# A hybrid decoder block on 8 cores: retention keys turned by TensorE instead of by a DMA transpose

**Profiler page.** How to read it: one execution, slowest core, us unless ns; L and a number is a source line. 1 busy time by engine, 2 the same in 40 slices (tenths; PEclk the granted TensorE clock), 3 DMA queues, 4 the chain that set the end, 5 groups by cost and what they waited for, 6 DMA issues and landing times.

```text
span 2052.4 us, 49580 instructions; the slowest of 8 cores (2036.6 to 2052.4 us)
## 1 busy us (share of the span) xinstructions
PE 1962.8 (96%) x16425; PEld 1378.1 (67%) x16556; DVE 1167.2 (57%) x1963; ACT 829.1 (40%) x1820; POOL 785.9 (38%) x1008
## 2 busy tenths in 40 slices
PE   6999999989999989999999998999999979999997
PEld 3556666657777778778778776888888834444443
DVE  4875666657776624444444445666656645555553
ACT  4544554545555532323323335666666601111111
POOL 4303444434343235545522232566663311122211
PEclk9999999999999999999999999999999989999999
DMA  9958888977778898787555537556665875554441
GB/s 172 200 94 186 171 196 188 193 176 191 178 172 161 150 199 220 216 224 198 155 155 152 132 121 255 167 181 183 186 183 163 272 262 179 185 180 164 175 164 72
DMA packets 343577, 368.00 MB, mean 179 GB/s; under 512 B 214816, under 2 KB 269216, under 8 KB 338464
## 3 DMA queue, kind: packets, MB, share of 16 engines
q1 hardware_dynamic: 327168, 331.26, 57.2%
q0 software_dynamic: 15296, 22.55, 8.0%
q10 hardware_dynamic: 864, 11.01, 1.6%
HBM read 210.87 MB, written 125.83 MB: 164 GB/s over the span
## 4 chain that ended last, share of the span: by engine, by line
PE 80%; DMA 8%; DVE 4%; issue 3%; ACT 2%; SPq 1%; POOL 1%; DVEq 0%; ACTq 0%; POOLq 0%
PE bank L1879 18%; PE bank L1548 13%; PE bank L1207 10%; PE bank L594 9%; PE bank L1200 8%; PE bank L588 7%; PE bank L1262 5%; DMA PTs<-P 3%; DMA u_s<-uo 2%; PE bank L396 2%; PE bank L406 2%; DMA xb<-xprev 1%; PE bank L686 1%; PE bank L692 1%; PE bank L720 1%
## 5 line engine op out<-in xcount | busy, mean ns | idle before, releaser
L1548 PE MATMUL bank<-hb,wu 128*128 128x256 bf16 x2560 | 303.5, 273 | 14.4 <-ACT u L1626 9.5
L1879 PE MATMUL bank<-wv,uc 128*128 128x512 bf16 x1255 | 282.8, 382 | 12.0 <-DVE f L1988 10.7
L1548 PEld LDWEIGHTS bank<-hb,wu 128*128 128x128 bf16 x2560 | 249.2, 98 | 48.7 <-issue 18.4
L594 PE MATMUL bank<-winA,xT 128*128 128x512 bf16 (+1 forms) x1225 | 245.5, 347 | 3.3
L1207 PE MATMUL bank<-xTg,wg 128*128 128x256 bf16 x2048 | 235.8, 274 | 3.6 <-DMA xTg<-xT_s 3.4
L1879 PEld LDWEIGHTS bank<-wv,uc 128*128 128x128 bf16 x1280 | 125.8, 98 | 164.3 <-issue 15.1
L1207 PEld LDWEIGHTS bank<-xTg,wg 128*128 128x128 bf16 x2048 | 200.9, 98 | 31.3 <-issue 4.0
L588 PE MATMUL bank<-xT,winA 128*128 128x128 bf16 x3336 | 202.4, 219 | 0.0
L588 PEld LDWEIGHTS bank<-xT,winA 128*128 128x128 bf16 x3336 | 189.1, 98 | 7.4
L594 PEld LDWEIGHTS bank<-winA,xT 128*128 128x128 bf16 x1288 | 114.5, 98 | 108.8 <-issue 3.3
L1410 POOL TENSOR_TENSOR mT<-t,t 128x512 bf16<-128x512 f32 x64 | 81.0, 1266 | 198.2 <-DVE t L1371 198.2
(11 more groups left out here) (141 smaller groups left out, 3356.8 us busy)
## 6 DMA issues: line engine op xcount, KB each, us to landing
u_s<-uo SPq DMA_DIRECT2D x128, 256.0 KB, 3.1
uT<-u_s SPq DMA_DIRECT2D x16, 2048.0 KB, 7.9
xin<-x SPq DMA_DIRECT2D x32, 512.0 KB, 4.9
xres<-x SPq DMA_DIRECT2D x32, 512.0 KB, 5.0
out<-xres SPq DMA_DIRECT2D x32, 512.0 KB, 3.5
cx<-out SPq DMA_DIRECT2D x16, 1024.0 KB, 6.4
out<-cx SPq DMA_DIRECT2D x32, 512.0 KB, 2.6
wv<-wv_s SPq DMA_DIRECT2D x14, 1024.0 KB, 15.0
```

The lines of the kernel that those rows point to most:

```text
L594: ins = pe.matmul(bank[b][:, off:off + n], lhsT=xT[c % 3][:, k, :], rhs=winA[:, k, c0:c0 + n], start=(k == 0), stop=(k == 7))
L1548: ins = pe.matmul(bank[b][:, t * 256:(t + 1) * 256], lhsT=wu[q][:, p - 1, k, t * 128:(t + 1) * 128], rhs=rhs(k), start=(first and t == 0 a ...
L1879: ins = pe.matmul(bank[b][:], lhsT=lhs(k // 2, k % 2), rhs=wv[p][k // 8][:, k % 8, :], start=(first and k == 0), stop=(k == 15), skip_grou ...
```

**Starting point.**

| what | value |
|---|---|
| time, median of 3 runs | 2058.13 us (2054.22 to 2059.99) |
| the profiled execution's own time | 2054.0 us |
| its span, slowest core (6) | 2052.4 us; all cores 2036.6 to 2052.4 us |
| PE busy | 1962.8 us, 96% of the span |
| PE weight loads | 1378.1 us, 67% |
| DVE, ACT, POOL busy | 57%, 40%, 38% |
| chain that ended last | PE 80%, DMA 8%, DVE 4%, issue 3% |
| DMA `PTs<-P` on that chain | 3% |
| `kdec<-krT` | 32 issues by SP, not on the chain's list |

**Computes.**

```python
qk = jnp.einsum('bnihd,bnjhd->bnhij', q, k) * decay[None, None]
o_inner = jnp.einsum('bnhij,bnjhe->bnihe', qk, v)
k_dec = k * jnp.exp(log_gamma[None, :] * (C - 1.0 - pos)[:, None])[None, None, :, :, None]
kv = jnp.einsum('bnjhd,bnjhe->nbhde', k_dec, v)
...
return chunk_decay * s + kv_n, s
...
o_cross = jnp.einsum('bnihd,nbhde->bnihe', q_dec, s_prev)
o = (o_inner + o_cross).reshape(B, T, H, dv)
```

**Patch.** The DMA transpose of the keys goes. TensorE turns `krT` by four transposes (one a head) against the identity, in the order after `qs(c+1)`, into bank 1, read as bf16; ACT copies the result to `kdec` after its copy of `qsT`. `v_hi`, which overwrites bank 1, and `kv`, which reads `kdec`, both wait for ACT's copy (`ac_kd`). DVE's guard on reusing `krT` is now TensorE's turn (`pe_kt`). SP's queue loses `keys` and with it the wait for `ve_kr` and `pe_kv`.

```diff
+        def turn(c):
+            pe.wait_ge(ve_kr, c + 1)
+            for h in range(4):
+                ins = pe.transpose(out=bankh[1][:, h * 128:(h + 1) * 128], in_=krT[c % 2][:, h, :], identity=ident[:])
+            ins.then_inc(pe_kt, 1)
+
         def v_hi(c):
-            pe.wait_ge(ve_kr, c + 1)
+            pe.wait_ge(ac_kd, c + 1)
             tok(c, VR + 512, 512, 1, 0).then_inc(pe_v, 1)
...
         def kv(c):
-            pe.wait_ge(ld_kd[c % 2], 16 * (c // 2 + 1))
+            pe.wait_ge(ac_kd, c + 1)
...
                 qs(c + 1)
+                turn(c + 1)
                 ksvs(c + 1)
...
+        def turned(c):
+            act.wait_ge(pe_kt, c + 1)
+            if c >= 2:
+                act.wait_ge(pe_kv, 2 * (c - 1))
+            act.copy(out=kdec[c % 2][:].rearrange("p h t -> p (h t)"), in_=bankh[1][:, 0:512]).then_inc(ac_kd, 1)
...
                 qs(c + 1)
+                turned(c + 1)
                 v_part(c + 1, 0)
...
-                dve.wait_ge(ld_kd[c % 2], 16 * (c // 2))
+                dve.wait_ge(pe_kt, c - 1)
...
-        def keys(c):
-            sp.wait_ge(ve_kr, c + 1)
-            if c >= 2:
-                sp.wait_ge(pe_kv, 2 * (c - 1))
-            sp.dma_start_transpose(out=kdec[c % 2][:], in_=krT[c % 2][:].rearrange("p h t -> p (h t)")
-                                   ).then_inc(ld_kd[c % 2], 16)
...
             probs(c, 0)
-            if c + 1 < NT:
-                keys(c + 1)
             probs(c, 1)
```

More of the change, by code:

```diff
@@ L302, in build @@
     ld_xT = [sem("ld_xT%d" % i) for i in range(3)]
-    ld_kd = [sem("ld_kd%d" % i) for i in range(2)]
+    pe_kt, ac_kd = sem("pe_kt"), sem("ac_kd")
     ld_PT = [sem("ld_PT%d" % i) for i in range(2)]
@@ L738, in pe_first @@
         qs(0)
+        turn(0)
         ksvs(0)
@@ L848, in act_first @@
         qs(0)
+        turned(0)
         v_part(0, 0)
@@ L1152, in sp_first @@
         load_rows(sp, 2)
-        keys(0)
         sp_turn(sp, 1)
```

**Effect.** Run time stayed within half a per cent, down by 0.33%.

Over 20 runs of each kernel the median went from 2059.4 to 2053.67 us. The ratio is 0.9967, with a 95% interval of 0.9957 to 0.9977: 6.8 us less, 4.7 to 8.9. The prediction said 2055.1 us, 3.0 less, in a range from 2046 to 2062; the time lies in it. The bound of 0.3% that it drew runs through the interval. A later repeat of both kernels gave 2049.86 against 2053.84 us, ratio 0.9991 (0.997 to 1.0013), which alone does not tell the two apart. The medians count all runs, also those in which some cores had a lower clock and which took up to 2387 us; the ratios compare the others. Of the nine runs of the changed kernel compared in the repeat, one took 2068.84 us, 17 us more than any other; the medians of the runs compared, 2048.53 and 2053.23 us, give 0.9977. The two intervals overlap narrowly; together they say that the gain is a few us.

A forecast was written before the change was run, and what follows sets the result against it. PE bounds the kernel, busy 96% of the span, with 25.05 us lost in 16 early chunks, mostly waiting for `PTs`. Costliest chunk -4.99, eight chunks -1.6, transposes +3.6: -3.0, so 2055.1 us, range 2046 to 2062.

The forecast's parts named there:

- The bound of 0.3%: For the whole run time: a measurement tells no change from one below 0.3%, 6.2 us.
- The costliest chunk: First-stage chunk of 22.55 us: second half of `PTs` goes 2 us ahead of the gate weights; 17.56 us, gain 4.99.
- the sum: Whole kernel: -4.99 - 1.6 + 3.6 = -3.0 us, from 2058.13 to 2055.1 us.
- Only the transposes count: Rival: the stretched issue stays in another place, the eight chunks stay; +2.0 us, 2060.1 us, chance 0.12.
- The eight chunks: Every second early chunk, 147.38 us together: second half of `PTs` still 0.3 us behind the weights; gain 0.2 each, 1.6 us.
- about 0.9 us after the weights, however early it was issued: In the eight chunks: landing of the second half of `PTs` if q1 stands still once q0 has started.
- the second half gets through: Rival: queues share the engines, all waits in the eight chunks go; -11.7 us, 2046.4 us, chance 0.2.
- full conflict: Rival: in the eight chunks the second half lands 6.5 us after issue; in all +7.6 us, 2065.7 us, chance 0.09.
- what is left is the work of the keys' transfer itself: In the eight chunks: the removed transfer, just ahead of the weights, gives 0.2 us a chunk, 1.6 us.
- The transposes: TensorE's row: four cost 0.225 us a chunk, paid in 15 chunks without a wait; 3.6 us with the one before the loop.
- ACT's copy and PE's wait for `krT`: Copy of 0.58 to 0.65 us in ACT's idle time, slack 1.1 us before `v_hi`; `krT` ready before PE; cost nothing.
- within 0.3%: Outcome for the whole run time: same as before, change below 6.2 us; chance 0.56.

**Why the prediction came out as it did.**

**The costliest chunk: right.** The kernel after, core 6, the same chunk; what answers to the earlier trace rows:

```profile
421.40 3.89 SPq L1155 DMA_TRANSPOSE PTs<-P  x2
425.79 0.64 ACT L817 COPY kdec<-bank 128x512 bf16<-128x512 bf16 x1
426.00 0.65 POOL L1077 DMA_DIRECT2D wg<-w_in  x1
429.35 0.65 PE L726 MATMUL bank<-vs,PTs 128*128 128x65 bf16 x16
```

The second half goes at 421.40 + 3.89 - 1.24 = 424.05, 2.65 after the first and 1.95 ahead of the weights, and PE reaches L726 without a wait. The chunk takes 17.50 us, against 17.56 forecast. That is 5.05 us on this core against the 4.99 of the sum, but 3.6 in the mean over the cores, since the others had 19.1 to 22.6 there before. In this execution no other transfer took over the stretched issue in this chunk. In the repeat the second half's own issue was stretched on some cores, to 2.05 us on core 6 without harm and to 2.70 on core 0, whose chunk took 18.86. "Only the transposes count" has fallen.

**The eight chunks: the order of the landings right, the term too small.** The sum had 0.2 us a chunk; it was 0.55 and 0.52 in the two pairs of executions, each in the mean over 64 cases (eight chunks, eight cores). The sign that it named, that PE still waits about a microsecond in each, did not come: the mean wait fell from 1.08 to 0.36 us (repeats: 0.93 to 0.40), and in 20 of the 64 chunks (29 in the repeat) it is under 0.1 us, so that the transposes are paid there. One of the eight chunks in the kernel after, core 6, answering to the earlier trace rows:

```profile
333.82 3.88 SPq L1155 DMA_TRANSPOSE PTs<-P  x2
336.21 0.65 POOL L1077 DMA_DIRECT2D wg<-w_in  x1
342.68 0.64 PE L726 MATMUL bank<-vs,PTs 128*128 128x65 bf16 x16 [0.74 <-DMA PTs<-P]
```

and its DMA queues in two stretches of that chunk, columns as in the earlier trace rows: first 338 to 340 us, then 340.8 to 342.4.

```profile
q0 software_dynamic: 93, 0.19, 83.1%
...
q1 hardware_dynamic: 1276, 0.32, 103.3%
q0 software_dynamic: 3, 0.00, 0.8%
```

The second half is issued at 333.82 + 3.88 - 1.24 = 336.46, 0.25 us behind the weights (forecast 0.3). From 338 to 340 us, with the half already issued, q0 moves 93 packets and q1 does not appear at all, though with the weights out of the way such a half has landed 3.6 us after its issue (the mean of the experiment with later weights). From 340 to 340.8 both move, 44 packets and 417; when the weights are through, q1 moves 1276 packets in 1.6 us. In the 64 cases the half is issued 0.27 us after the weights in place of 1.12, and it lands 0.97 us after them in place of 1.12 (1.07 and 1.08 in the repeats). So "about 0.9 us after the weights, however early it was issued" held, and "the second half gets through" and "full conflict" have both fallen. By the rule on arbitration of the Trainium skill, "DMA: Bandwidth & Descriptors", section "Queues, rings and completion order", an engine takes turns between its queues but drains a whole packet, typically 9 to 17 descriptors, before it switches. The prediction read this as sharing from the start, and the row from 338 to 340 us has no turn of q1 at all. But that does not speak against the rule itself: the weights are 144 of what the profile counts as packets (4 before 338 us, 93, 44 and 3), nine for each of the 16 engines. If these are the section's descriptors, an engine's whole share of the weights fits into one packet. No run here shows how they are grouped.

What was mis-sized is the step "what is left is the work of the keys' transfer itself". The weights' own time from issue to landing fell from 5.24 to 4.87 us (repeats: 5.14 to 4.81), that is by 0.33 to 0.37 where 0.2 was taken; the lag behind them gave 0.15 more in the first pair and 0.01 in the second, where some 0.2 of the 0.52 is not divided up. With the keys sent later, the weights took 4.61. The 0.2 had been chosen with no row behind it, though the earlier trace rows held one: 1143 packets in 2 us, so the keys' 128 KB, in packets of the same 256 bytes, are 512 of them, or 0.9 us. The middle of 0 and 0.9, as an estimate, is 0.45, and the sum would have been -5.0.

**The transposes: right in size, partly offset.** Calm chunks take 17.13 us, to the hundredth, and 0.22 us for four is confirmed from both sides (none, and eight). What the sum missed is that the 15 calm chunks of before were calm on core 6 but not on all: in the mean they took 254.8 us, 1.2 over 15 x 16.91, in a few longer chunks of up to 18.4 us; after the change none took over 17.5 (17.2 in the repeat). So the stage paid 2.3 us there in place of 3.4. That core 6 stood for all cores was the weak step, here and in chunk 14, with errors of opposite sign.

**ACT's copy and PE's wait for `krT`: right.** The copy takes 0.64 us (nearest row 0.58, upper bound 0.65) and lies in idle time. The kernel after, a calm chunk of core 6, answering to the earlier trace rows:

```profile
491.82 0.69 DVE L904 TENSOR_TENSOR krT<-bank,ktab 128x512 bf16<-128x512 f32 x1 [0.33 <-PE bank L588]
492.29 1.95 PE L588 MATMUL bank<-xT,winA 128*128 128x128 bf16 x32
494.07 0.39 PE L649 MATMUL bank<-ident,krT 128*128 128x128 bf16 x4
494.30 0.61 PE L588 MATMUL bank<-xT,winA 128*128 128x128 bf16 x8
495.07 0.64 ACT L817 COPY kdec<-bank 128x512 bf16<-128x512 bf16 x1
497.23 0.58 ACT L823 CAST v<-bank 128x512 bf16<-128x512 f32 x1 [1.51 <-PE bank L594]
```

`krT` is ready at 492.51, and PE comes to it at 494.07. The transposes take 494.30 - 494.07 = 0.23 us of PE's row. ACT still has 1.51 us of idle time before the values.

**The sum.** Forecast -3.0; by the stages -4.9 in the mean over the cores: -3.6 (forecast -5.0), -4.3 (-1.6), +2.3 (+3.4), and +0.8 for chunk 0 and the even chunks (0), which no run here settles. The run times gave -6.8, and in the repeat -1.9 by the ratio and -4.7 by the medians of the runs compared. The forecast had "within 0.3%" as the likeliest and gave faster 0.3. The time lies in the range, but the sum came as near as it did partly by luck: the odd chunks gave 2.7 us more than forecast and the calm ones cost 1.1 less, and against that chunk 14 gave 1.4 less and 0.8 was lost in chunk 0 and the even ones. Nothing beyond scatter was given back in the stages after.

What stays open: why an issue on SP is stretched in chunk 14 (2.42 us and 1.97 instead of 1.19), and why the software queue keeps the transposes waiting. The stretching is not peculiar to chunk 14, and the trace has a trail: in the two executions of the kernel before, over 165 to 700 us and all cores, 220 issues of `PTs` and `kdec` took over 1.6 us, and in 144 of them a packet of q8, which the profile calls an instruction queue, began meanwhile, against 72 of the 1244 shorter ones. That they go together is shown, that one causes the other is not. How much of the 0.2% between the two measurements of the same pair is the chip that they ran on is open too.

**What to carry to other kernels.**

When a transfer is to be taken off a queue, ask first whether it is its work or its place that costs. Here one line moved down in SP's queue gave what four transposes and a copy a chunk gave, without their price. Moving the rival transfer on POOL gave more in the odd chunks than either (137.25 us, against 140.58 and 141.05); in the run times its interval overlaps that of the line moved on SP. A transfer that has a deadline should be issued well ahead of a large one in another queue, or the large one after it. Here about two microseconds were safe in nearly all cases, three quarters of one or less never, and an issue just behind the large one cost less than one just ahead. And a term taken between two far bounds wants a row of its own: count the packets of what is removed.

**What was not expected of the hardware.**

- While one 256 KB transfer of POOL's software queue is under way, a DMA transpose of SP's hardware queue, issued shortly after it, hardly moves for over 2 us: 93 packets against none in 2 us, 76 against 32 in another chunk. It lands about 1 us after the other (median 0.96 to 0.98 in each of the ten executions in which the weights go first, 64 cases each), whether it was issued 0.27 or 1.12 us behind. Issued 0.17 us ahead it still came late; issued 1.95 us ahead it did not.
- Transposes of 128x128 bf16 in a row on TensorE cost 0.056 us each from start to start, though each takes 0.22 from start to end.
- The first chunk's length differs by 2.3 us in the mean over the cores between two executions of the same kernel (21.49 and 19.21). A single execution of each kernel can't say what a change does to it.
